# Rows of the second norms loaded in the output projection's stage, and only for streams in use

### Which function is being tuned?

```python
def rmsnorm(x, g):
    xf = x.astype(F32)
    y = xf * lax.rsqrt(jnp.mean(xf * xf, axis=-1, keepdims=True) + EPS)
    return (y * g.astype(F32)).astype(x.dtype)

def modulate(h, shift, scale):
    return h * (1 + scale) + shift
...
        mx = [m[:, None, :] for m in modulation(c, w_mod[i], b_mod[i])]
        mc = modulation(c_ctx, w_mod[i], b_mod[i])
        hx = modulate(rmsnorm(x, norm1[i]), mx[0], mx[1])
        hc = modulate(rmsnorm(h, norm1[i]), mc[0], mc[1])
...
        (mixer; its output projection, times the gate mx[2] or mc[2], is added to x or h)
        (second norm: norm2[i] with mx[3], mx[4] or mc[3], mc[4], then the experts)
```

### What was edited?

The rows of a norm and their semaphore become an object, `NormVectors`, with one scale and one shift buffer for each stream that is named. For the second norms it is made outside the projection's stage, and its loads are issued in `turn_h` behind the projection's weights and gate rows. Layer 0's second norm names both streams (stream 0 for `keep`), layer 1's both norms name stream 0 only; their loads go from five rows to three and the scale operations from two to one. The first norms still load inside the norm's own block.

```diff
--- before.py
+++ after.py
@@ -248,29 +248,43 @@
                 mods.store(pool)
-def modulated_norm(nc, m, a, layer, sub, gain_name, tiles, h_of, prefetch=None, keep=None):
-    shift_at, scale_at = 3 * sub * D, (3 * sub + 1) * D
-    with Stage(nc, f"n{layer}{sub}") as s:
-        gain = s.sb("gain", [P, D])
-        scale, shift = s.sb("scale", [P, 2, D]), s.sb("shift", [P, 2, D])
+class NormVectors:
+    def __init__(self, m, a, s, layer, sub, gain_name, streams):
+        self.m, self.a, self.layer, self.gain_name, self.streams = m, a, layer, gain_name, streams
+        self.shift_at, self.scale_at = 3 * sub * D, (3 * sub + 1) * D
+        self.gain, self.loaded = s.sb("gain", [P, D]), s.sem("vectors_loaded")
+        self.scale = {st: s.sb(f"scale{st}", [P, D]) for st in streams}
+        self.shift = {st: s.sb(f"shift{st}", [P, D]) for st in streams}
+        self.all_loaded = 16 * (1 + 2 * len(streams))
+    def load(self, sp):
+        sp.dma_start(self.gain[:, :], rows(self.a[self.gain_name][self.layer:self.layer + 1, :])).then_inc(self.loaded, 16)
+        for st in self.streams:
+            for dst, at in ((self.scale[st], self.scale_at), (self.shift[st], self.shift_at)):
+                sp.dma_start(dst[:, :], rows(self.m.mods[self.layer, st:st + 1, at:at + D])).then_inc(self.loaded, 16)
+def modulated_norm(nc, m, name, vec, tiles, h_of, prefetch=None, keep=None):
+    with Stage(nc, name) as s:
+        scale, shift = vec.scale, vec.shift
         sq = s.sb("sq", [P, D])
         ss = s.sb("ss", [P, NT])
-        loaded, rms_ready, h_ready = s.sem("loaded"), s.sem("rms_ready"), s.sem("h_ready")
+        rms_ready, h_ready = s.sem("rms_ready"), s.sem("h_ready")
         turned, copied, scaled, kept = s.sem("turned"), s.sem("copied"), s.sem("scaled"), s.sem("kept")
         with nc.Block() as block:
             @block.sync
             def _(sp):
-                sp.dma_start(gain[:, :], rows(a[gain_name][layer:layer + 1, :])).then_inc(loaded, 16)
-                for st in range(2):
-                    sp.dma_start(scale[:, st, :], rows(m.mods[layer, st:st + 1, scale_at:scale_at + D])).then_inc(loaded, 16)
-                    sp.dma_start(shift[:, st, :], rows(m.mods[layer, st:st + 1, shift_at:shift_at + D])).then_inc(loaded, 16)
                 if prefetch:
                     prefetch(sp)
                 if keep is not None:
                     sp.wait_ge(scaled, 1)
-                    sp.dma_start(keep, scale[0:1, 0, :]).then_inc(kept, 16)
+                    sp.dma_start(keep, scale[0][0:1, :]).then_inc(kept, 16)
                     sp.wait_ge(kept, 16)
             @block.scalar
@@ -288,10 +302,10 @@
             @block.vector
             def _(dve):
-                dve.wait_ge(loaded, 80)
-                for st in range(2):
-                    dve.scalar_tensor_tensor(out=scale[:, st, :], in0=scale[:, st, :], scalar=1.0,
-                                             in1=gain[:, :], op0=ALU.add, op1=ALU.mult)
+                dve.wait_ge(vec.loaded, vec.all_loaded)
+                for st in vec.streams:
+                    dve.scalar_tensor_tensor(out=scale[st][:, :], in0=scale[st][:, :], scalar=1.0,
+                                             in1=vec.gain[:, :], op0=ALU.add, op1=ALU.mult)
                 dve.drain()
                 dve.sem_inc(scaled, 1)
                 dve.wait_ge(rms_ready, 1)
@@ -300,9 +314,9 @@
                 for t in tiles:
                     st = 1 if t < CT else 0
                     dve.scalar_tensor_tensor(out=h_of(t), in0=m.R[:, t, :], scalar=ss[:, t:t + 1],
-                                             in1=scale[:, st, :], op0=ALU.mult, op1=ALU.mult)
-                    dve.drain()
-                    dve.tensor_tensor(h_of(t), h_of(t), shift[:, st, :], ALU.add).then_inc(h_ready, 1)
+                                             in1=scale[st][:, :], op0=ALU.mult, op1=ALU.mult)
+                    dve.drain()
+                    dve.tensor_tensor(h_of(t), h_of(t), shift[st][:, :], ALU.add).then_inc(h_ready, 1)
             @block.tensor
             def _(pe):
@@ -2579,19 +2593,33 @@
             with (nc.sbuf_tensor("Qc", [P, CT, D], F32) as m.Qc, nc.sbuf_tensor("hT0", [P, KC, TOK], F32) as m.hT):
                 with nc.sbuf_tensor("Hn", [P, NT, D], F32) as Hn, Stage(nc, "win0") as s:
                     pre, mods = InWeights(m, a, s), Modulation(m, a, s, 0, [1, 2], 2, (4, 5))
-                    modulated_norm(nc, m, a, 0, 0, "norm1", range(NT), lambda t: Hn[:, t, :], pre.prefetch)
+                    with Stage(nc, "v00") as sv:
+                        vec = NormVectors(m, a, sv, 0, 0, "norm1", (0, 1))
+                        def prefetch(sp):
+                            vec.load(sp)
+                            pre.prefetch(sp)
+                        modulated_norm(nc, m, "n00", vec, range(NT), lambda t: Hn[:, t, :], prefetch)
                     project_heads(nc, m, a, pre, mods)
                 turn_heads(nc, m)
                 context_attention(nc, m, a)
                 head_norm(nc, m, a, "gn0", m.Qc, CTILES, [(0, A_HEADS, A_DV, a["a_gn"])], factor=1.0 - LAM_INIT)
-                with Stage(nc, "wout0") as s:
-                    pre = ProjectWeights(nc, m, s, a["e_w_out"], BANK, gate=m.mods[0, :, 2 * D:3 * D])
-                    turn_h(nc, m, "th0", CTILES, lambda t: m.Qc[:, t, :], pre.prefetch)
-                    project(nc, m, "pout0", pre, CTILES)
-                with Stage(nc, "pre0") as s:
-                    pre = FirstWeights(nc, m, a, s, 0)
-                    modulated_norm(nc, m, a, 0, 1, "norm2", CTILES, lambda t: m.H[:, t, :], pre.prefetch, m.n2_scale)
-                    first_scores(nc, m, a, 0, CTILES, pre)
+                with Stage(nc, "v01") as sv:
+                    vec = NormVectors(m, a, sv, 0, 1, "norm2", (0, 1))
+                    with Stage(nc, "wout0") as s:
+                        pre = ProjectWeights(nc, m, s, a["e_w_out"], BANK, gate=m.mods[0, :, 2 * D:3 * D])
+                        def prefetch(sp):
+                            pre.prefetch(sp)
+                            vec.load(sp)
+                        turn_h(nc, m, "th0", CTILES, lambda t: m.Qc[:, t, :], prefetch)
+                        project(nc, m, "pout0", pre, CTILES)
+                    with Stage(nc, "pre0") as s:
+                        pre = FirstWeights(nc, m, a, s, 0)
+                        modulated_norm(nc, m, "n01", vec, CTILES, lambda t: m.H[:, t, :], pre.prefetch, m.n2_scale)
+                        first_scores(nc, m, a, 0, CTILES, pre)
             run_experts(nc, m, a, 0, range(NT), False, lambda s, added: BesideFirst(m, a, s, added),
                         lambda t: m.H[:, t % 3, :], 8, 1, 2)
@@ -2602,13 +2630,16 @@
                     pre = ProjectWeights(nc, m, s, a["o_w_in"][0], ODD_IN // 4)
                     unparked = s.sem("unparked")
+                    vec = NormVectors(m, a, s, 1, 0, "norm1", (0,))
                     def prefetch(sp):
+                        vec.load(sp)
                         pre.prefetch(sp)
                         for c in range(NextFront.CHUNKS):
                             sp.dma_start(m.Z[:, 0:4, c * NextFront.COLS:(c + 1) * NextFront.COLS],
                                          m.parked[c].rearrange("p (x c) -> p x c", c=NextFront.COLS)).then_inc(unparked, 16)
-                    modulated_norm(nc, m, a, 1, 0, "norm1", [4, 5], h_of, prefetch)
+                    modulated_norm(nc, m, "n10", vec, [4, 5], h_of, prefetch)
                     project(nc, m, "pin1", pre, [4, 5], out=m.Z, landed=(unparked, 16 * NextFront.CHUNKS))
                 with nc.sbuf_tensor("LG", [P, NT, 2 * G_HEADS * G_DK], F32) as m.LG:
                     m.KV = m.hT[:, :, :].rearrange("p k c -> p (k c)").rearrange("p (t d) -> p t d", d=D)
@@ -2617,14 +2648,21 @@
                         latents(nc, m, a)
                         latent_attention(nc, m)
                     linear_attention(nc, m, a)
-            with Stage(nc, "wout1") as s:
-                pre = ProjectWeights(nc, m, s, a["o_w_out"][0], BANK, gate=m.mods[1, :, 2 * D:3 * D])
-                turn_h(nc, m, "th1", XTILES, h_of, pre.prefetch)
-                project(nc, m, "pout1", pre, XTILES)
-            with Stage(nc, "pre1") as s:
-                pre = FirstWeights(nc, m, a, s, 1)
-                modulated_norm(nc, m, a, 1, 1, "norm2", XTILES, h_of, pre.prefetch)
-                first_scores(nc, m, a, 1, [CT], pre)
+            with Stage(nc, "v11") as sv:
+                vec = NormVectors(m, a, sv, 1, 1, "norm2", (0,))
+                with Stage(nc, "wout1") as s:
+                    pre = ProjectWeights(nc, m, s, a["o_w_out"][0], BANK, gate=m.mods[1, :, 2 * D:3 * D])
+                    def prefetch(sp):
+                        pre.prefetch(sp)
+                        vec.load(sp)
+                    turn_h(nc, m, "th1", XTILES, h_of, prefetch)
```

(5 more changed lines are left out.)

### What did one profiled run look like?

One profiled execution on the slowest core, in us unless ns is written; L12 is line 12 of the kernel. 1 busy time (PEld: TensorE's weight loads), 2 busy tenths in 40 slices (PEclk: granted clock), 3 DMA queues, 4 the chain that ended last, 5 costly groups with the idle time before them and its releaser, 6 DMA issues. The chain is left out here.

```text
span 4699.8 us, 43871 instructions
## 1 busy us (share of the span) xinstructions
PE 3852.5 (82%) x12290; PEld 1941.7 (41%) x12290; DVE 2649.4 (56%) x5743; ACT 1679.2 (36%) x4984; POOL 1776.3 (38%) x1362
## 2 busy tenths in 40 slices
PE   6987688899898998888989966886698787777777
PEld 2443534454454554444444434663454222222222
DVE  3432577666756756755744425442645776666544
ACT  1111155444544444433333313411233333333333
POOL 0100044444344443444544402000134555655775
PEclk9986789999999999999999988858799999999999
DMA  4262499999999999999999950002699999999998
GB/s 171 110 253 81 147 411 402 419 420 420 404 420 420 412 420 419 415 420 421 420 418 419 418 195 18 2 1 89 247 419 405 421 422 421 421 419 417 421 421 358
DMA packets 264022, 1569.45 MB, mean 334 GB/s; under 512 B 32097, under 2 KB 56321, under 8 KB 92514
## 3 DMA queue, kind: packets, MB, share of 16 engines
q0 software_dynamic: 185088, 1342.36, 68.9%
q1 hardware_dynamic: 76754, 220.81, 12.5%
q10 hardware_dynamic: 1936, 3.48, 0.2%
HBM read 1551.89 MB, written 14.65 MB: 333 GB/s over the span
## 5 line engine op out<-in xcount | busy, mean ns | idle before, releaser
L2520 PE MATMUL ps<-ex_ring,ex_diag 128*128 128x512 f32 x5120 | 2504.0, 622 | 536.7 <-ACT ex_diag L2509 523.9
L2389 POOL DMA_INDIRECT ex_ring<-in_p_uv,ex_expert x1280 | 1706.0, 1333 | 1960.3 <-PE ps L2520 1430.1
L2483 DVE SCALAR_TENSOR_TENSOR ex_ring<-ex_ring,H 128x1024 f32<-128x1024 f32 x1280 | 1563.8, 1225 | 1247.2 <-DMA ex_ring<-in_p_uv,ex_expert 1235.1
L2520 PEld LDWEIGHTS ps<-ex_ring,ex_diag 128*128 128x128 f32 x5120 | 925.6, 194 | 1833.7 <-ACT ex_diag L2509 1030.4
L2503 ACT ACTIVATE ex_act_w<-ex_dots 128x1 f32<-128x1 f32 x1280 | 258.2, 202 | 1562.7 <-DVE ex_ring L2483 1558.2
L2509 ACT ACTIVATE ex_diag<-ident_sb,ex_weight 128x128 f32<-128x128 f32 x1280 | 513.9, 401 | 92.8 <-issue 3.2
L2505 ACT ACTIVATE ex_weight<-ex_act_w,ex_gates 128x1 f32<-128x1 f32 x1280 | 377.0, 295 | 90.1 <-issue 2.7
L669 PE MATMUL ps<-win_w,hT 128*128 128x512 f32 (+1 forms) x480 | 190.2, 553 | 1.9 <-PEq L262 1.4
L445 POOL TENSOR_TENSOR R<-R,pout_tmp 128x512 f32<-128x512 f32 x12 | 15.2, 1263 | 407.3 <-DVEq L436 407.3
L1899 PEld LDWEIGHTS ps<-bs_hT,bs_w 128*128 128x128 f32 x1024 | 131.1, 200 | 35.0 <-issue 35.0
L669 PEld LDWEIGHTS ps<-win_w,hT 128*128 128x128 f32 x480 | 89.7, 190 | 105.0 <-issue 102.8
(11 more groups left out here) (349 smaller groups left out, 3243.5 us busy)
## 6 DMA issues: line engine op xcount, KB each, us to landing
bs_w<-in_p_wqk SPq DMA_DIRECT2D x80, 576.0 KB, 8.4
ca_mod_w<-in_w_mod SPq DMA_DIRECT2D x24, 1024.0 KB, 9.8
ex_ring<-in_p_uv,ex_expert POOLq DMA_INDIRECT x1280, 14.7
pre_w<-in_p_wqk SPq DMA_DIRECT2D x32, 576.0 KB, 4.3
win_mod_w<-in_w_mod SPq DMA_DIRECT2D x16, 1024.0 KB, 4.8
bs_w<-in_e_w_out_tiles SPq DMA_DIRECT2D x32, 512.0 KB, 7.9
win_w<-in_e_w_in SPq DMA_DIRECT2D x9, 1024.0 KB, 8.7
mod_mod_w<-in_w_mod SPq DMA_DIRECT2D x8, 1024.0 KB, 14.8
```

The source lines that it names most:

```text
L2389: pool.indirect_dma_start(ring[:, r, :], None, uv_rows, bass.IndirectOffsetOnAxis(ap=expert[:, t % 2, n:n + 1], axis=0),).then_inc(landed[ ...
L2483: dve.scalar_tensor_tensor(out=ring[:, r, 0:D], in0=ring[:, r, 0:D], scalar=1.0, in1=h_of(t + t0), op0=ALU.mult, op1=ALU.mult, accum_out=d ...
L2520: mm = pe.matmul(mix_banks(t)[:, half, :], diag[:, b, :], ring[:, r, D + half * BANK:D + (half + 1) * BANK], start=(n == 0), stop=(n == SL ...
```

### How fast was the old version?

| what | value |
|---|---|
| time, median of 3 | 4690.49 us (4684.67 to 4693.1) |
| span of the profiled execution | 4699.8 us |
| PE busy | 3852.5 us (82%) |
| DVE busy | 2649.4 us (56%) |
| ACT busy | 1679.2 us (36%) |
| POOL busy | 1776.3 us (38%) |
| DMA, mean of the core | 334 GB/s |

### Did it help?

New time over old: 0.9959, so close to no change.

The changed kernel takes 4667.93 us (median of 20 runs, 4660.43 to 4689.88) where the kernel before takes 4688.48 us (20 runs, 4676.03 to 4693.72). The medians differ by 20.5 us. The ratio on record is 0.9959 (the medians alone give 0.9956), 95% interval [0.9949, 0.9969]: 19 us less, between 14.5 and 23.9.

A forecast was written before the change was run, and what follows sets the result against it. Each stage was taken to end with its last engine, DMA in both second norms. Savings of 11.5 + 8.4 + 2.5 less 1.1 us of queue cost gave 21.3 us off 4688.48, so 4669 us, range 4659 to 4681.

The forecast's parts named there:

- Layer 0's wait: Layer 0's second norm: VectorE's 13.63 us idle for the last modulation row goes and scale operations overlap the squares, 11.5 us saved.
- Layer 1's: Layer 1's second norm: root there at 3262.0, scales at 3270.4; one scale vector done early saves 8.4 us.
- The queue's cost in layer 0: SyncE ahead of layer 0's projection: about 0.6 us a row, five rows, so TensorE starts 1.1 us late.
- Layer 1's three rows: SyncE ahead of layer 1's projection: three added rows should fit under the wait for weights.
- The first norm of layer 1: Loses two of five rows and one scale operation in a stage ended by SyncE's blocked issues: 2.5 us off.
- The scores' weights: After both second norms: issued 1 to 3 us earlier, so they should not become the new wait.
- The missing term: TensorE's granted clock: no size in the sum; lowered only in the way to no gain, in the gap before the projections.
- The total: Whole kernel: 21.3 us saved, all in serial stages ahead of the experts; 0.88 chance of faster by over 0.2%.
- The case against: Every added issue blocks 3.6 us, projections start 15.7 and 8 us late, TensorE's clock drops: 4694 us; within 0.2% given 0.10.

### Why was the prediction right, and where one term missed?

The change moves the loads of the second norms' weight, scale and shift rows from the norm's block to the block ahead of the output projection, and loads one stream instead of two in layer 1. The kernel went from 4688.48 to 4667.93 us, ratio 0.9959, 95% interval [0.9949, 0.9969]; the forecast was 4669 us, within 4659 to 4681.

**The main cause is that VectorE no longer waits for the rows in the second norms.** From the first square to the first normalise it took 14.5 us in layer 0 and 13.8 us in layer 1 (means of three profiles), and takes 3.03 and 5.47 us now, 19.9 us less in all. With the rows put back into the norms' blocks, and only the cut of the streams left, the waits came back (14.57 and 9.98 us), layer 0's stage lost its whole gain, and the kernel took 4679.9 us. With them put back in layer 0 alone it took 4680.1 us. The kernel before, timed beside these two, took 4687.9 us with wide scatter (4663 to 4712), and neither interval excludes that they are as slow as it; what shows the cause is the wait that comes and goes in the traces. With the early rows kept and only the second stream loaded again in layer 1 the kernel took 4672.2 us, and the steps put the cut of the streams at 5.2 us, so the early loading is the larger part. The Trainium skill, "DMA: Bandwidth & Descriptors", section "Rules for kernel authors", advises to issue a DMA early, compute, and wait on its semaphore late. The trace agrees: in layer 0 the last row is issued 35 us ahead of its use, in front of 31 us of matmuls, and the releaser in front of the scale operations is no DMA any more.

**Step by step.**

- Layer 0's wait was forecast at 11.5 us saved. Measured: 14.66 - 3.03 = 11.6.
- Layer 1's was forecast at 8.4 us. Measured: 13.97 - 5.47 = 8.5. Of it about 3.9 us would have come from two rows and one scale operation less even with the rows loaded in the norm (13.84 against 9.98 us).
- The queue's cost in layer 0 was forecast at 0.6 us a row and a projection that starts 1.1 us late, for SyncE's issues would end after the weights had landed. Measured: 0.60 to 0.64 us a row, and 8.99 against 7.95 us from the first issue to the first matmul, 1.04 us late, with SyncE as the releaser. Two small misses cancelled here: with the gaps between them the five rows held SyncE for 3.3 us where 2.9 were forecast, and the meeting of the engines took 0.6 us where about 1 was.
- Layer 1's three rows were to fit under the wait for the weights. Measured: 7.97 against 7.94 us from the first issue to the first matmul. It was a close fit: SyncE's last issue ended 0.60 us before that matmul, and in layer 0 the meeting took as long. With five rows they do not fit any more: 9.30 us.
- The first norm of layer 1 was to gain 2.5 us by two rows and a scale operation less, in a stage that SyncE's issues end. The figure did not follow from its own working, for two landings 1.45 us apart make 2.9. The path was right: from the first row's issue to the end of SyncE's last it took 22.0 us instead of 25.0, and the projection starts 3.0 us earlier. Its first 32 matmuls then took 16.27 us instead of 14.96, with a granted clock of 0.54 in the first 6 us instead of 0.73. Up to the next stage's first load 1.7 us are left against the profile that the forecast used, 2.8 against the mean of three.
- The scores' weights, issued 2.8 and 2.5 us earlier against the first square, were not to become the new wait. They did not: the score matmuls start 8.35 us after the first normalise in layer 0 and 13.46 in layer 1, where it was 8.46 and 13.42.
- The missing term is TensorE's granted clock behind the norms. The forecast left it out of the sum and had it only in the case against. After the shorter pause the first 32 score matmuls of layer 0 took 7.14 us where they took 9.05, and those of layer 1 took 5.66 where they took 3.81. The granted clock was 1.00 in the first 7 us of layer 0's scores and 0.72 before; in the first 3 us of layer 1's it was 0.50 and 1.00 before. Against the profile before the two nearly cancel. They are no fixed effect either: in three profiles of the kernel before, the step from the first of these matmuls to the first one against the keys (`pre_w,es_qT`) was 8.89, 9.91 and 8.74 us in layer 0 and 3.64, 5.17 and 3.65 us in layer 1. In the changed kernel it was 6.98 and 5.50 us, the same to 0.01 us when only the second stream was loaded again in layer 1, and with five more rows loaded ahead of the projections 8.82 us in layer 0. The Trainium skill, "TensorE: Matmul & The Clock Gate", section "What's actually happening", says that the number of matmuls at the low clock changes from run to run of one kernel; these three profiles agree.
- The total fits better than its parts, which is luck. Layer 0's stage was forecast to gain 10.4 us and gained 12.1 against the mean of three profiles; layer 1's was forecast to gain 8.4 and gained 7.3. With the 2.8 us of layer 1's first norm the steps give 22.3 us, where the forecast had 21.3 and the timed medians 20.5.

**The case against**, that every added issue blocks for 3.6 us like the second gate row, did not happen: the added rows took 0.60 to 1.08 us each. With five useless rows more, those five took 1.2 us each in layer 0 and 1.0 us in layer 1, and the kernel took 4681.4 us. So there was a real cost in that direction, and the change stays short of most of it: ten rows in layer 0 start the projection 7.3 us late, five rows 1 us. The forecast put the projections 15.7 and 8 us late in that case, which takes about 0.5 us for the meeting of the engines where its own sum took 1 us.

**What would have misled.** The two profiles differ by 40.7 us, the timed runs by 20.5. The context attention ahead of the change took 114.9 us in the profile before and 94.1 in the one after, with the same work. It is TensorE's clock: of the stretch from 300 to 400 us the mean granted clock was 0.65 of 2.4 GHz in one and 0.86 in the other, and the kernel before, profiled again, showed 0.65 and then 0.83. The touched stages by themselves give 21.2 us, near the 20.5 of the timed runs. Whether the old code meets the slow case more often is open, as is how each of the runs with a part undone would rank by time alone: their intervals are 13 to 24 us wide, and their verdicts rest on the steps in the traces.

### What carries over to other kernels?

Where a stage begins with a wait for small, broadcast loads whose data have long been in memory, issue them in the stage before, behind the loads that it needs first; the gain is the distance from the last landing to the next wait in line (here ScalarE's root), not the whole wait. Price the issues too: in layer 0 SyncE's issues became what the next block waited for. Count the added issues against the wait that now ends that block, and drop rows that nobody uses before moving the rest. And set two profiles side by side step by step, untouched stages included, before a difference of a few tenths of a per cent is given to the change.

### What did the runs show of the hardware that was not expected?

- TensorE at the low level of 1.2 GHz in the middle of dense work. In the profile before, TensorE was busy 96% of the time from 360 to 400 us, and the granted clock was 0.50 throughout; from 360 to 380 us it was 1.00 in the changed kernel's profile and 0.91 in the third profile of the kernel before. The context attention took 19 us longer in the slow case. The span of the whole kernel before moved by less, 4699.8 and 4700.7 us against 4688.8, still more than half of what the change brings. What set the clock is not known.

The profile before and the changed kernel, 360 to 380 us: length, busy time of PE, PEld, DVE, ACT and POOL (instructions), granted clock, DMA share, GB/s:

```profile
360.00:380.00 20.00, 19.15 (x64) 8.59 (x63) 7.08 (x20) 3.90 (x14) 2.05 (x4) 0.50 0.30 106
```

```profile
360.00:380.00 20.00, 18.36 (x113) 9.18 (x110) 9.74 (x33) 7.89 (x28) 2.05 (x4) 1.00 0.40 154
```

- The cost of one row's issue on SyncE differed with what had been issued ahead of it. At the start of a norm's block the first four rows took 0.33 to 0.43 us each and the fifth 0.59 to 0.74. Behind the projection's weights and gate rows a row took 0.59 to 0.65 us, with single ones at 0.84 and 1.08. The five spare rows behind those took 1.2 us each in layer 0 and 1.0 in layer 1, and the second gate row right behind the weights 3.2 to 3.7.
- A pause of TensorE of 3.60 us instead of 2.08 in front of layer 1's projection went with a granted clock of 0.72 instead of 1.00 in its first 6 us, and the first 64 matmuls took 1.7 us more (29.40 against 27.73). After a pause of 7.06 us the clock was 0.65 and they took 29.78.
